# Both heads' keys in one tile: score matmuls over 64 rows instead of 128 in an encoder kernel

## What was changed

Keys of both heads go into one tile; a score matmul reads the 64 rows of its own head from the key tile and from the query tile. The key eviction is one operation over 128 rows instead of two over 64. The zero padding between heads and the memsets for it are gone; the margins before and after the sequence are still cleared.

```diff
-        kbuf = [[Xb(b, u * 5120, 5120, BF16) for u in range(2)] for b in range(2)]
+        kbuf = [Xb(b, 0, 5120, BF16) for b in range(2)]
-        kb = [Gv(27136 + u * 4096, 4096, BF16) for u in range(2)]
+        kb = Gv(27136, 4096, BF16)
...
-            dst = [(rows, kbuf[b][u][rows, 256 + n * 512:256 + (n + 1) * 512], False) for u, rows in ((0, U0), (1, U1))]
+            dst = [(ALLP, kbuf[b][:, 256 + n * 512:256 + (n + 1) * 512], False)]
...
-            out = qk_unit(l, ("KVB", l), 0, 256, n, 27, [(U0, kb[0][U0, n * 512:(n + 1) * 512], False),
-                                                        (U1, kb[1][U1, n * 512:(n + 1) * 512], False)], banks, stat, lambda: None)
+            out = qk_unit(l, ("KVB", l), 0, 256, n, 27, [(ALLP, kb[:, n * 512:(n + 1) * 512], False)], banks, stat, lambda: None)
...
+                rows = (U0, U1)[u]
...
-                        lhsT = ap(kbuf[buf][u], 256 + r, [[16, 128]])
-                        rhs = ap(qv_[buf], 32 * r, [[512, 4], [1, 32]])
+                        lhsT = ap(kbuf[buf][rows], 256 + r, [[16, 128]])
+                        rhs = ap(qv_[buf][rows], 32 * r, [[512, 4], [1, 32]])
...
-                    qv = qv_[buf]
+                    rows = (U0, U1)[u]
+                    qv, ku = qv_[buf][rows], kbuf[buf][rows]
...
-                        return ap(kbuf[buf][u], 256 + 128 * j - 64, [[1, 128]])
+                        return ap(ku, 256 + 128 * j - 64, [[1, 128]])
...
-                                qk.append((ap(kbuf[buf][u], r + 512 * j, [[4, 128]]), qa, c0, c0 + 128))
+                                qk.append((ap(ku, r + 512 * j, [[4, 128]]), qa, c0, c0 + 128))
...
-                        st = dict(qk=[(kb[u][:, kt * 128:(kt + 1) * 128], qb_blk(slice(0, 128), b), 0, 512)],
+                        st = dict(qk=[(kb[(U0, U1)[u], kt * 128:(kt + 1) * 128], qb_blk((U0, U1)[u], b), 0, 512)],
...
-                    for u, z in ((0, U1), (1, U0)):
-                        if after():
-                            e.wait_ge(sem["clr"], done[0] - 1)
-                        e.memset(kbuf[n][u][z, :], 0.0).then_inc(sem["clr"], 1)
-                        v = U0 if u == 0 else U1
-                        after()
+                    if after():
                         e.wait_ge(sem["clr"], done[0] - 1)
-                        e.memset(kbuf[n][u].rearrange("p (a t) -> p a t", a=10)[v, 0:10:9, :], 0.0).then_inc(sem["clr"], 1)
+                    e.memset(kbuf[n].rearrange("p (a t) -> p a t", a=10)[:, 0:10:9, :], 0.0).then_inc(sem["clr"], 1)
...
-                    for dst, val in ((kb[0][U1, :], 0.0), (kb[1][U0, :], 0.0), (vb[:, :, 64:128], 1.0)):
-                        after()
-                        e.wait_ge(sem["clr"], done[0] - 1)
-                        e.memset(dst, val).then_inc(sem["clr"], 1)
+                    after()
+                    e.wait_ge(sem["clr"], done[0] - 1)
+                    e.memset(vb[:, :, 64:128], 1.0).then_inc(sem["clr"], 1)
```

More of the change, by code:

```diff
@@ L817, in clear_x @@
             put("clrx", n=n, h=("hn", h_at[n] + 8), stores=region_at[n])
-            clr_x[l][n] = tick("clr", 4)
+            clr_x[l][n] = tick("clr", 1)
         def clear_vt(gate, l):
@@ L825, in clear_kb @@
             put("clrkb", gates=gates)
-            clr_kb[l] = tick("clr", 3)
+            clr_kb[l] = tick("clr", 1)
         def flips(which):
```

## The computation

```python
proj = rmsnorm(x) @ w_in[l]
qa, ka, va, qb, kb, vb, ga, gb = split(proj)      # q and k are RMS-normed per head
ya = dilated_mixer(qa, ka, va)    # 8 heads; windows (128,1), (512,4), (2048,16), keys by stride
yb = banded_attention(qb, kb, vb) # 8 query heads, 2 key heads, +-128 tokens, sink
merged = sigmoid(ga) * (ya @ w_branch_a[l]) + sigmoid(gb) * (yb @ w_branch_b[l])
x = x + merged @ w_out[l]
h = rmsnorm(x); x = x + (silu(h @ w_ffn_gate[l]) * (h @ w_ffn_up[l])) @ w_ffn_down[l]
h = rmsnorm(x); x = x + sigmoid(h @ w_ple_gate[l]) * (p[l] @ w_ple_proj[l])
# a score is sum over the 64 elements of a head of q*k
```

## Baseline

| | us |
|---|---|
| median of 3 runs | 2287.98 |
| profiled execution, its own time | 2288.25 |
| its span on the slowest core | 2286.7 |
| TensorE busy (matmuls) | 2099.0 (92%) |
| VectorE busy | 1175.2 (51%) |
| ScalarE busy | 946.8 (41%) |
| GpSimd busy | 186.7 (8%) |

### Its profile

How to read it: one execution, slowest core, us unless ns; L and a number is a source line. 1 busy time by engine, 2 the same in 40 slices (tenths; PEclk the granted TensorE clock), 3 DMA queues, 4 the chain that set the end, 5 groups by cost and what they waited for, 6 DMA issues and landing times.

```text
span 2286.7 us, 34182 instructions; the slowest of 8 cores (2281.0 to 2286.7 us)
## 1 busy us (share of the span) xinstructions
PE 2099.0 (92%) x11296; PEld 1028.3 (45%) x11296; DVE 1175.2 (51%) x1931; ACT 946.8 (41%) x1527; POOL 186.7 (8%) x201
## 2 busy tenths in 40 slices
PE   5887878899999999999988887798999999999998
PEld 1555533344444444444446555243444444444443
DVE  3788876565421221125856887765555112211276
ACT  4677886544321001113656778844443110011132
POOL 4110000010100000000130100000001000000000
PEclk8999999999999999999999999999999999999999
DMA  8641432455735303531253413413746532052113
GB/s 228 106 61 27 57 93 34 60 71 98 109 37 79 37 1 39 78 37 28 97 102 74 52 29 49 111 20 56 129 56 93 75 41 37 1 76 41 21 34 139
DMA packets 233795, 149.27 MB, mean 65 GB/s; under 512 B 87515, under 2 KB 211579, under 8 KB 233595
## 3 DMA queue, kind: packets, MB, share of 16 engines
q0 software_dynamic: 152240, 85.01, 29.5%
q1 hardware_dynamic: 81388, 62.08, 9.3%
HBM read 211.07 MB, written 21.00 MB: 101 GB/s over the span
## 4 chain that ended last, share of the span: by engine, by line
PE 79%; ACT 8%; issue 6%; DVE 5%; DMA 1%; ACTq 0%; DVEq 0%; SPq 0%
PE ps L1219 27%; PE ps L1124 14%; PE ps L1232 13%; PE ps L1194 5%; PE ps L1205 4%; PE ps L1244 4%; PE ps L1183 3%; PE ps L1165 3%; ACT YP L1320 2%; PE ps L1135 2%; ACT G L1327 2%; PE ps L1114 1%; DVE YP L1453 1%; PE ps L1253 1%; PE ps L1145 1%
## 5 line engine op out<-in xcount | busy, mean ns | idle before, releaser
L1219 PE MATMUL ps<-hT,ring 128*128 128x512 bf16 x2816 | 608.8, 379 | 0.0
L1124 PE MATMUL ps<-hT,ring 128*128 128x512 bf16 x1856 | 490.3, 389 | 26.2 <-ACT scr L1338 13.2
L1219 PEld LDWEIGHTS ps<-hT,ring 128*128 128x128 bf16 x2816 | 275.3, 98 | 332.5
L1320 ACT ACTIVATE YP<-ps 128x512 bf16<-128x512 f32 x504 | 290.7, 591 | 187.8 <-PE ps L1165 182.5
L1346 ACT ACTIVATE scr<-ps 128x512 f32<-128x512 f32 x176 | 95.5, 595 | 629.9 <-PE ps L1219 629.8
L1509 DVE TENSOR_TENSOR G<-ps,scr 128x512 bf16<-128x512 f32 x176 | 113.3, 686 | 465.6 <-PE ps L1219 465.6
L1232 PE MATMUL ps<-G,YP 128*128 128x512 bf16 x1408 | 305.2, 379 | 0.0
L1124 PEld LDWEIGHTS ps<-hT,ring 128*128 128x128 bf16 x1856 | 179.7, 100 | 198.7 <-issue 44.5
L1183 PE MATMUL ps<-YP,G 128*128 128x128 bf16 (+2 forms) x1272 | 201.8, 260 | 66.2 <-DVE X L1439 27.6
L1430 DVE TENSOR_TENSOR YP<-YP,Ebuf 128x512 bf16<-128x512 bf16 x504 | 202.6, 421 | 103.6 <-ACT YP L1320 100.3
L1232 PEld LDWEIGHTS ps<-G,YP 128*128 128x128 bf16 x1408 | 137.6, 98 | 166.3
(11 more groups left out here) (89 smaller groups left out, 1853.1 us busy)
## 6 DMA issues: line engine op xcount, KB each, us to landing
ring<-w_in POOLq DMA_DIRECT2D x42, 512.0 KB, 9.3
X<-x SPq DMA_DIRECT2D x16, 1024.0 KB, 18.6
YP<-w_ffn_down POOLq DMA_DIRECT2D x8, 1408.0 KB, 18.5
ring<-w_ffn_gate POOLq DMA_DIRECT2D x20, 512.0 KB, 8.5
ring<-w_ffn_up POOLq DMA_DIRECT2D x20, 512.0 KB, 10.2
ring<-w_out POOLq DMA_DIRECT2D x8, 1024.0 KB, 10.7
xscr<-X SPq DMA_DIRECT2D x8, 1024.0 KB, 4.2
X<-xscr SPq DMA_DIRECT2D x8, 1024.0 KB, 14.5
```

Source lines behind the costliest of these rows:

```text
L1124: mm = e.matmul(psb[bank["b"]][:, :], lhsT=it["lhsT"], rhs=it["rhs"], start=(k == 0), stop=(k == 7))
L1219: mm = e.matmul(psb[bank["b"]][:, :], lhsT=it["W"][:, wi, k, it["mi"] * 128:(it["mi"] + 1) * 128], rhs=hc(k, n), start=(k == 0), stop=(k = ...
L1320: e.activation(out=P[st["ps"]], in_=psb[bank["b"]][:, :], func=AF.Exp).then_inc(sem[bank["free"][0]], 1)
```

## Forecast, written ahead of the run

No engine was taken as the only limit in the two attention stages. Pauses of 87 us, less 20 us falling into idle time and 10 us of VectorE's saving, gave +57 us: 2345 us, range 2265 to 2430.

## Timing with the edit

The edit cost 2.4% of the run time.

The changed kernel takes 2342.49 us (median of 4 runs, 2342.0 to 2342.6) against 2287.98: a ratio of 1.0237, interval 1.0217 to 1.0258. It is 54 us slower. The profiled execution of the changed kernel took 2342.59 us, its span 2340.6 us.

A forecast was written before the change was run, and what follows sets the result against it.

The forecast's parts named there:

- The likeliest case: Attention: TensorE loses part of its pipeline at each row-count change, 87 us; slower by over 2% was given 0.57.
- The other side of the forecast: Row-count changes cost nothing, only VectorE's saving is left, about 2272 us; no chance of its own given.
- The price of a change: Up to 172 ns exposed at each of 2 x 504 row-count changes, 173 us in all; half taken, 87 us.
- about 20 us of the pauses: Attention: the part of the 87 us of pauses expected to fall into TensorE's idle time.
- VectorE's saving: Key evictions, mostly in attention: 40 x 0.75 = 30 us of VectorE work go, 10 us of them on the path.
- the main mechanism: TensorE runs its pipeline empty, at least in part, whenever the row count changes between matmuls; 87 us as an estimate.
- The memsets: The memsets that go are GpSimd's, and TensorE waits for none of them at length; no size given.

## Review

### Why the prediction was right, and which terms were off

**The cause.** Attention is a list of 504 steps, and in each the 64-row score matmuls stand between 128-row matmuls. At a change of row count TensorE loses 0.096 us, 1008 times on a core: 97 us gross. With the new key tile kept and only the contraction put back to 128 rows the kernel took 2271.81 us instead of 2342.49, so the row count costs 71 us. With 64 rows but the score matmuls of two steps one behind the other, 504 changes instead of 1008, the loss against the same order over 128 rows was about 16 us, instead of 54.

**The forecast, 2345 us against 2342.49 measured.** The likeliest case was that TensorE loses a part of its pipeline's length at every change, and a loss at every change is what the starts show: 312 to 319 ns from a 512-column matmul to one with another row count, 216 to one with the same. The other side of the forecast, that a change costs nothing and about 2272 us are left, is what the kernel does with the 128-row contraction put back (2271.81 us).

**The price of a change.** The prediction took half of 172 ns (a matmul alone, 227 ns, less its 55 ns in the stream), 87 us in all, as an estimate; measured are 93 to 103 ns, 97 us. The half was a guess that came out near. The traces show where the pause lies: the weight load, which had begun 0.22 us ahead of its matmul, begins 0.01 us ahead of it at a change, in both directions. A weight load is recorded at 93 to 111 ns, about as long as the pause, but by its recorded start it lies behind the pause and beside its matmul. Whether load and matmul wait for the pipeline to empty, or for something else, no run here separates. The Trainium skill, "TensorEngine Tiling (Array Packing)", Key Properties, says that a change of the tiling mode drains TensorE, and not a change of tile; the trace agrees as far as it goes, with 0.10 us at each change of row count, and with 64-row matmuls of two heads, on different rows, that start 3 ns apart.

**The terms that were off.** The prediction let about 20 us of the pauses fall into TensorE's idle time and 10 us of VectorE's saving shorten its waits, 30 us together. That was mis-sized: TensorE's idle time fell by 74 us, from 187.7 to 113.3. And a term was missing: the granted clock fell, from 0.977 to 0.960 as a mean of the cores, and in the first half of the second branch's attention from 0.92 to 0.75, though TensorE's busy share rose there. TensorE's busy time rose by 128 us: the recorded lengths cover the pauses, which are 97 us of it; the other 31 us are what is left. So the sum that came about is 97 + 31 - 74 = +54, where the prediction had 87 - 20 - 10 = +57. The spacing of starts tells more of the 31: summed over the slowest core of each kernel, the changes add 99 us, the starts right behind them 10, and slower matmuls at 1.2 GHz (427 ns behind 512 columns, not 216) 41, while shorter waits and gaps give back 95. In the terms of the prediction's sum, the cost was put 41 us too low (87 against 97 + 31) and the idle time that takes it up 44 us too low (30 against 74): the main mechanism, a loss at every change, was right, and that the sum came within 3 us was luck.

The clock's fall follows the number of changes: with half of them the part of the span lost to the clock grew by 21 us instead of 44. Over the 32 readings of the changed kernel's cores (four runs) a core with 1 us more lost to the clock has a span 0.52 us longer; by that, as an estimate, some 23 of the 71 us come through the clock and the rest from the pauses directly. The estimate is loose: over the cores of the other kernels the same figure lies between 0.19 and 0.58. No run holds the clock and keeps the pauses, so this split is not shown.

**VectorE's saving.** 30 us of evictions were to go, 10 us of them on the path. VectorE's busy time fell by 27 us. The new tile, with its shorter evictions and fewer memsets, is worth 17 us while TensorE has idle time (single tile, 128 rows: 2271.81 us against 2288.6 for the kernel before) and 9 us when TensorE is the limit (64 rows out of the old tiles, padded and evicted twice: 2351.45 us against 2342.49). The 10 us were right for the kernel as it was made. The memsets were foreseen to be off the path, and in the traces before and after no wait of TensorE, VectorE or ScalarE ends with GpSimd; no run took them away alone.

### What to carry to other kernels

Count how often the row count changes from one matmul to the next before cutting a contraction to the rows that it needs: rows of zeros cost TensorE nothing here (128-row matmuls of 512 columns follow each other after 216 ns, 64-row ones of the same head after 226), a change of row count costs 0.1 us each way, and with 504 short groups that cost 71 us, far more than the 9 to 17 us that the shorter evictions gave. If 64-row matmuls are wanted, put several groups one behind the other: with two, one pause served both, and the loss fell from 54 us to about 16. And when a change fills TensorE's idle time with pauses, read its granted clock as well: here the busy share rose while the clock fell, from 0.92 to 0.75 in one stretch.

### What the runs showed of the hardware that was not expected

The granted clock in a stretch in which TensorE was recorded busy 65.93 of 71 us was 0.75, lower than the 0.92 of the same work in the kernel before at 47.75 of 62 us. Recorded busy time covers the pauses: a 512-column matmul is recorded at 0.38 us or more, and the next starts 0.31 us behind it across a change, so the busy share doesn't tell of them.

In the run with the 64-row scores of two steps one behind the other, a pair at times holds both heads, one on rows 0 to 63 and one on rows 64 to 127. Such a pair on that run's timeline (the middle line; values before it, filling behind it):

```profile
381.75 0.59 PE L1195 MATMUL ps<-YP,G 128*128 128x512 bf16 x2
382.27 0.39 PE L1177 MATMUL ps<-X,G 64*128 64x512 bf16 x2
382.60 1.90 PE L1136 MATMUL ps<-hT,ring 128*128 128x512 bf16 x8
```

Two 512-column matmuls and a change took 0.33 us, about as long as one with its change (0.31 to 0.32 us), where a pair of the same head took 0.53 us: the two start 3 ns apart and run beside each other. There are 16 such pairs on each core. The Trainium skill, "TensorEngine Tiling (Array Packing)", Key Properties, says that different tiles can work in parallel; the trace agrees, with these 0.33 us.
